# A four-layer hybrid trunk on eight cores: the mixer's pieces placed otherwise in the steps

**Trace summary.** One profiled execution on the slowest core, in us unless ns is written; L12 is line 12 of the kernel. 1 busy time (PEld: TensorE's weight loads), 2 busy tenths in 40 slices (PEclk: granted clock), 3 DMA queues, 4 the chain that ended last, 5 costly groups with the idle time before them and its releaser, 6 DMA issues.

```text
span 4126.9 us, 51985 instructions; the slowest of 8 cores (4083.8 to 4126.9 us)
## 1 busy us (share of the span) xinstructions
PE 3338.3 (81%) x17280; PEld 1412.6 (34%) x17280; DVE 2082.5 (50%) x3513; ACT 1711.8 (41%) x2681; POOL 509.5 (12%) x928
## 2 busy tenths in 40 slices
PE   4486978879698796978969788796987969788698
PEld 2132433334233332433424333342433323333243
DVE  7455453565536455356554535445663553535543
ACT  5535343444434344343453434434443443433432
POOL 2010111111011010111101011010111101111000
PEclk8688888988888888888988888888898988888898
DMA  6565967749576684866848577584865848567466
GB/s 114 124 116 92 162 107 128 130 90 162 102 140 116 115 159 87 162 119 114 142 94 161 106 132 126 101 164 92 141 130 110 149 92 154 103 108 132 93 122 127
DMA packets 186434, 507.31 MB, mean 123 GB/s; under 512 B 52480, under 2 KB 57664, under 8 KB 179264
## 3 DMA queue, kind: packets, MB, share of 16 engines
q0 software_dynamic: 131312, 387.21, 58.8%
q1 hardware_dynamic: 54864, 116.78, 8.4%
HBM read 837.59 MB, written 53.48 MB: 216 GB/s over the span
## 4 chain that ended last, share of the span: by engine, by line
PE 62%; ACT 12%; DVE 12%; issue 9%; DMA 3%; SPq 0%; DVEq 0%; ACTq 0%; POOLq 0%
PE ps L296 62%; DVE fcv L909 2%; ACT rstd L611 2%; ACT L626 2%; DVE Pst L909 2%; ACT L623 2%; ACT fcv L611 2%; DMA ring<-w_down 1%; ACT SQ L611 1%; DVE PT L901 1%; DVE Am L909 1%; ACT XB L611 1%; DVE yS L909 1%; ACT cyb L866 1%; DVE XB L909 1%
## 5 line engine op out<-in xcount | busy, mean ns | idle before, releaser
L296 PE MATMUL ps<-Af,ring 128*128 128x512 bf16 x5632 | 1455.5, 419 | 14.9 <-DVE Af L909 7.4
L909 DVE SCALAR_TENSOR_TENSOR fcv<-ps,pp,fcv 128x511 f32<-128x511 f32 x704 | 524.8, 745 | 892.7 <-ACT cyb L866 890.7
L296 PE MATMUL ps<-Am,mring 128*128 128x512 bf16 x2816 | 739.5, 422 | 189.0 <-DVE qT L901 62.0
L296 PEld LDWEIGHTS ps<-Af,ring 128*128 128x128 bf16 x5632 | 583.8, 106 | 819.6 <-issue 393.8
L611 ACT ACTIVATE fcv<-ps,pp 128x512 f32<-128x512 f32 x352 | 272.9, 775 | 1234.0 <-PE ps L296 1228.5
L296 PE MATMUL ps<-interm,ring 128*128 128x512 bf16 x2816 | 687.2, 404 | 9.8 <-DMA ring<-w_down 9.3
L296 PEld LDWEIGHTS ps<-Am,mring 128*128 128x128 bf16 x2816 | 291.0, 106 | 622.2 <-issue 450.5
L901 DVE TENSOR_TENSOR XB<-XB,ps 128x1024 f32<-128x1024 f32 (+1 forms) x192 | 165.8, 865 | 600.9 <-PE ps L296 598.2
L611 ACT ACTIVATE SQ<-XB 128x512 bf16<-128x512 f32 (+1 forms) x192 | 143.3, 768 | 739.9 <-DVE XB L901 685.5
L1304 POOL DMA_DIRECT2D ring<-w_up x352 | 187.3, 532 | 1975.3 <-PE ps L296 1931.3
L296 PEld LDWEIGHTS ps<-interm,ring 128*128 128x128 bf16 x2816 | 288.7, 103 | 386.3 <-issue 192.2
(11 more groups left out here) (198 smaller groups left out, 2628.7 us busy)
## 6 DMA issues: line engine op xcount, KB each, us to landing
ring<-w_up POOLq DMA_DIRECT2D x352, 512.0 KB, 6.4
ring<-w_down POOLq DMA_DIRECT2D x128, 704.0 KB, 8.1
mring<-w_in POOLq DMA_DIRECT2D x288, 256.0 KB, 7.6
mring<-w_out POOLq DMA_DIRECT2D x128, 256.0 KB, 4.8
xs<-XB SPq DMA_DIRECT2D x48, 512.0 KB, 8.2
XB<-xs SPq DMA_DIRECT2D x12, 2048.0 KB, 11.1
XB<-x SPq DMA_DIRECT2D x8, 2048.0 KB, 11.9
hm<-interm SPq DMA_DIRECT2D x15, 1024.0 KB, 10.3
```

The lines of the kernel that those rows point to most:

```text
L296: return e.matmul(out, lhsT=lhsT, rhs=rhs, start=start, stop=stop, skip_group_check=True, **kw)
L909: return e.scalar_tensor_tensor(out=out, in0=in0, scalar=scalar, in1=in1, op0=op0, op1=op1)
```

**Starting point.**

| what | value |
|---|---|
| time, median of 3 runs | 4113.35 us (4088.11 to 4349.59) |
| the profiled execution's own time | 4128.52 us |
| its span (the slowest core) | 4126.9 us |
| spans of the eight cores | 4083.8 to 4126.9 us |
| PE busy | 3338.3 us (81%) |
| DVE busy | 2082.5 us (50%) |
| ACT busy | 1711.8 us (41%) |
| POOL busy | 509.5 us (12%) |
| chain that ended last | PE 62%, ACT 12%, DVE 12%, issue 9%, DMA 3% |

**Task.**

```python
def gla_mixer(q, k, v, g, gk_low, w_gk_up, b_gk, norm_g):
    ...
    gk = jax.nn.log_sigmoid((gk_low @ w_gk_up + b_gk).astype(f32)) / GLA_GATE_NORM
    ...
    o = (o_intra + o_inter).transpose(0, 2, 3, 1, 4).reshape(B, L, H, DV)
    o = rmsnorm(o, norm_g).reshape(B, L, H * DV).astype(q.dtype)
    return o * jax.nn.silu(g)

def conv_ffn(h, w_up, conv_w, conv_b, w_down):
    up, gv = jnp.split(h @ w_up, 2, axis=-1)
    up = causal_dwconv(up, conv_w, conv_b)
    return (jax.nn.gelu(up) * gv) @ w_down
...
    for l in range(DEPTH):
        h = rmsnorm(x, attn_norm[l])
        q, k, v, g, gk_low, s5_u, rg_x, rg_gate = jnp.split(h @ w_in[l], splits, axis=-1)
        y_gla = gla_mixer(q, k, v, g, gk_low, gla_w_gk_up[l], gla_b_gk[l], gla_norm[l])
        y_s5 = rmsnorm(s5_mixer(...), s5_norm[l])
        y_rg = rmsnorm(rglru_mixer(...), rg_norm[l])
        x = x + jnp.concatenate([y_gla, y_s5, y_rg], axis=-1) @ w_out[l]
        h = rmsnorm(x, mlp_norm[l])
        x = x + conv_ffn(h, w_up[l], mlp_conv_w[l], mlp_conv_b[l], w_down[l])
    return rmsnorm(x, final_norm)
```

**Modification.** Every engine's order of work in a slot changes, and the arithmetic nearly stays. On ScalarE and VectorE the mixer's piece of a step comes ahead of the up tile's eviction and convolution. The pieces get other steps: the recurrence's gates go from steps 7 and 8 to 4 and 6, the output gates g1 to g3 to steps 10 and 11, the GLA scores from steps 13 to 16 to steps 12 to 15, VectorE's state chain from steps 14 to 17 to steps 13 to 16, `gla_out` of the first pair from step 18 to 17. The recurrence keeps its decay in `rstd`; its square is taken on ScalarE, and 1 + 2^-23 in `one_up` takes the place of the clamp 0.9999995. `rot_in` and `gate` use other buffers. In slot -1 the tables and the norms are placed between the mixer's pieces in other steps, and the norm of block 2 is made like the later blocks' norms, in the tail of that slot and the first steps of the next. The diff, cut to its core:

```diff
+    SET_DVE = {21: ('b',), 22: ('xr',), 23: ('xi',), 24: ('a',), 25: ('er',), 26: ('ab',), 27: ('ei',)}
+    SET_PE = {24: ('wh0', 'wh1'), 25: ('wh2', 'wh3'), 28: ('kt0',), 29: ('kt1',)}
+    SET_ACT = {25: ('wh0', 'wh1', 'sin'), 26: ('wh2', 'wh3'), 27: ('cos',), 29: ('kt0', 'kt1')}
+    SET_DVE_0 = {1: ('a',), 4: ('er',), 5: ('ab', 'ei')}
+    SET_PE_0 = {2: ('wh0', 'wh1'), 3: ('wh2', 'wh3'), 6: ('kt0',), 7: ('kt1',)}
+    SET_ACT_0 = {3: ('wh0', 'wh1'), 4: ('wh2', 'wh3'), 5: ('sin', 'cos'), 7: ('kt0',), 8: ('kt1',)}
...
                 vproj(n, 1, M0)
+                act(n, 'e1')
+                gates(n, 0)
             elif s == 5:
                 act(n, 'v0')
                 vproj(n, 2, M1)
+                act(n, ('ti', 0))
+                s5_in(n)
+            elif s == 6:
                 act(n, 'v1')
                 vproj(n, 3, M0)
-                s5_in(n)
-            elif s == 6:
+                act(n, 'v2')
+                proj(n, 'q0', M1)
+                dve(n, ('i', 3))
+                gates(n, 1)
...
             elif s == 10:
+                dve(n, 'k1')
+                proj(n, 'g1', M0)
+                dve(n, 'g0')
+                proj(n, 'g2', M1)
                 dve(n, 'y0')
                 ktrans(n)
             elif s == 11:
-                dve(n, 'g3')
+                dve(n, 'g1')
+                proj(n, 'g3', M0)
+            elif s == 12:
                 act(n, 'yb')
                 for kk in range(2):
+                    dve(n, 'g%d' % (2 + kk))
                     for k in range(2):
-                        ins = mm(B(M0 + kk), wglu[:, k, kk * 128:(kk + 1) * 128], y2b[:, k, :], k == 0, k == 1)
+                        ins = mm(B(M1 - kk), wglu[:, k, kk * 128:(kk + 1) * 128], y2b[:, k, :], k == 0, k == 1)
                     mx_pe.did(ins, n, 'glu%d' % kk)
+                act(n, 'kt')
+                dve(n, 'y1')
+                scores(n, 0, 0)
             elif s == 13:
+                dve(n, ('P', 0, 3))
+                scores(n, 0, 1)
+            elif s == 14:
                 act(n, 'sqs')
                 for nm, b, q in (('nr', M0, 0), ('ns', M1, 2)):
                     for i in range(2):
                         ins = mm(B(b), onesb[:], SQ[:, q + i, :], i == 0, i == 1)
                     mx_pe.did(ins, n, nm)
-                act(n, 'kt')
-                scores(n, 0, 0)
-            elif s == 14:
-                dve(n, ('P', 0, 3))
-                scores(n, 0, 1)
-            elif s == 15:
-                act(n, 'ex')
-                act(n, ('R', 0, 3))
-                pv_inter(n, 0, 0)
                 dve(n, ('P', 0, 7))
                 scores(n, 1, 0)
-            elif s == 16:
+            elif s == 15:
+                act(n, 'ln')
                 act(n, ('R', 0, 7))
+                pv_inter(n, 0, 0)
                 pv_inter(n, 0, 1)
                 dve(n, ('P', 1, 3))
                 scores(n, 1, 1)
-            elif s == 17:
-                act(n, ('so', 0))
+            elif s in (16, 19):
+                p = (s - 16) // 3
+                act(n, ('so', p))
                 dve(n, ('P', 1, 7))
                 for hl in range(2):
                     ins = mm(B(M2 + hl), onesb[:], SQ[:, 4 + hl, :], True, True)
-                mx_pe.did(ins, n, ('ss', 0))
+                mx_pe.did(ins, n, ('ss', p))
             elif s == 18:
                 act(n, ('R', 1, 7))
                 dve(n, ('f', 0, 1))
                 pv_inter(n, 1, 0)
                 pv_inter(n, 1, 1)
...
+        def rg_tanh(n, k):
+            l = n // 4
+            for i, (nm, c0, dst) in enumerate((('gr', PP_RBA, rstd[:, k, :]), ('gi', PP_RBX, U(n, 6 + k, 7 + k)[:, 0, :]))):
+                pe(n, (nm, k))
+                mx_act.did(act(dst, B(M2 + i), AF.Tanh, scale=0.5, bias=pcol(l, c0 + k)), n, (('tr', 'ti')[i], k))
+
+        def gate_tanh(n, i):
+            pe(n, 'g%d' % i)
+            if i >= 2:
+                dve(n, 'g%d' % (i - 2))
+            mx_act.did(act(U(n, i % 2, i % 2 + 1)[:, 0, :], B(M1 - i % 2), AF.Tanh, scale=0.5), n, 'tg%d' % i)
 
         def states(n, p, lo, hi):
...
             elif s == 3:
                 evict(n, 'rx1', rx[:, 1, 3:515], M0)
                 exp_set()
+                if n >= 1:
+                    e.wait_ge(n1_dve.h, n1_dve.end(n - 1))
                 if n >= 2:
-                    e.wait_ge(n1_dve.h, n1_dve.end(n - 2))
                     e.wait_ge(xst_l.h, xst_l.after(4 * min(n - 1, 12)))
                 if n >= 14:
                     e.wait_ge(out_l.h, out_l.after(n - 13))
-                if n == 1:
-                    e.wait_ge(pn_dve.h, pn_dve.end(3))
                 for p in range(2):
...
                 dve(n, ('c', 0, 3))
                 mx_act.did(e.copy(out=xcb[:, 0, :], in_=xc[:, 0, :]), n, 'xb0')
...
+            elif s == 7:
+                rg_tanh(n, 1)
+                evict(n, 'v3', vtok[:, 3, :], M0)
+            elif s == 8:
                 exp_set()
                 own(n, ('tr', 1))
                 for k in range(2):
-                    mx_act.did(act(U(n, k, k + 1)[:, 0, :], U(n, k, k + 1)[:, 0, :], AF.Exp, scale=rgc[:, l, k:k + 1], bias=rgc[:, l, k:k + 1]),
-                               n, 'a%d' % k)
-                dve(n, 'a2')
-                mx_act.did(act(U(n, 2, 4), U(n, 2, 4), AF.Ln, scale=-1.0, bias=1.0), n, 'lq')
+                    mx_act.did(act(rstd[:, k, :], rstd[:, k, :], AF.Exp, scale=rgc[:, l, k:k + 1], bias=rgc[:, l, k:k + 1]), n, 'a%d' % k)
+                own(n, 'a1')
+                mx_act.did(act(U(n, 2, 4), rstd[:], AF.Square), n, 'a2')
+                own(n, 'a2')
+                mx_act.did(act(U(n, 2, 4), U(n, 2, 4), AF.Ln, scale=-1.0, bias=one_up), n, 'lq')
                 own(n, 'lq')
                 mx_act.did(act(U(n, 2, 4), U(n, 2, 4), AF.Exp, scale=0.5), n, 'xq')
                 gelu_set()
+            elif s == 9:
+                gate_tanh(n, 0)
             elif s == 11:
                 dve(n, 'y1')
...
+            elif s == 13:
                 for kk in range(2):
                     pe(n, 'glu%d' % kk)
-                    mx_act.did(act(U(n, 4 + kk, 5 + kk)[:, 0, :], B(M0 + kk), AF.Tanh, scale=0.5, bias=pcol(l, PP_BGLU + kk)), n, 'tl%d' % kk)
-            elif s == 13:
-                dve(n, 'rm')
-                mx_act.did(act(SQ[:, 0:2, :], xc[:], AF.Square), n, 'sqr')
+                    mx_act.did(act(U(n, 4 + kk, 5 + kk)[:, 0, :], B(M1 - kk), AF.Tanh, scale=0.5, bias=pcol(l, PP_BGLU + kk)), n, 'tl%d' % kk)
+                states(n, 0, 0, 4)
...
             for s in range(NQ):
-                if s == 0 and t > 0:
+                if s == 0 and t >= 0:
                     n1_square(t - 1, 7)
+                if n < NB:
+                    mix(n, s)
+                if s == 1 and t >= 0:
+                    n1_rstd(t - 1)
                 if t >= 0 and s < NJ:
                     j, l = s, t // 4
                     if j >= 3:
@@ -858,37 +868,23 @@
                     elif t > 0:
                         e.wait_ge(ff_dve.h, ff_dve.at(t - 1, ('tt', 21)))
                     else:
-                        e.wait_ge(pn_dve.h, pn_dve.end(3))
+                        e.wait_ge(pn_dve.h, pn_dve.end(2))
                     e.wait_ge(ff_pe.h, ff_pe.at(t, ('u', j)))
                     ff_act.did(act(fcv[j % 3][:], B(ubank(j)), AF.Identity, scale=pcol(l, PP_MCW + 44 + j), bias=pcol(l, PP_MCB + j)), t, ('a', j))
                     if t > 0 and j == 0:
...
-                        pn_rstd((s - 1) // 6)
+                    at = SET_ACT_0 if t < 0 else SET_ACT
+                    if t < 0 or (n % 4 == 3 and n // 4 < 3):
+                        for w in at.get(s, ()):
+                            setup((n + 1) // 4, w)
+                    if t < 0 and s in (9, 15):
+                        pn_square((s - 3) // 6)
+                    if t < 0 and s in (11, 17):
+                        pn_rstd((s - 5) // 6)
                 if t >= 0 and s < NJ:
...
+        def q_scale(n, p):
+            act(n, 'eq')
+            pe(n, 'q%d' % p)
+            mx_dve.did(tt_(qT[:, p, :], B(M1 - p), U(n, 0, 2)[:, p, :], ALU.mult), n, 'q%d' % p)
+
+        def k_scale(n, p):
+            act(n, 'ek')
+            pe(n, 'k%d' % p)
+            mx_dve.did(tt_(kT[:, p, :], B(M1 - p), U(n, 4, 6)[:, p, :], ALU.mult), n, 'k%d' % p)
 
         def chain(n, p, hf):
...
             l = n // 4
             act(n, ('gex', p))
-            if p == 1:
-                own(n, ('fm', 0, 1))
+            own(n, ('fm', 0, 1) if p else ('S', 1))
...
+            elif s == 11:
+                gate(n, 1)
+                gate(n, 2)
+                mx_dve.did(tt_(xc[:], U(n, 2, 4), rgT[:], ALU.mult), n, 'rm')
             elif s == 12:
-                mx_dve.did(tt_(xc[:], U(n, 2, 4), rgT[:], ALU.mult), n, 'rm')
+                gate(n, 3)
+            elif s == 13:
+                chain(n, 0, 0)
                 act(n, 'tl1')
```

(115 more changed lines are left out.)

271 lines of the change are left out of this document (95 added, 176 removed), and 8 rows, old and new, of the table mx_pe.

**Effect.** Change in run time: -11.8%.

The changed kernel takes 3631.76 us (median of 4 runs, 3596.91 to 3773.78) against 4100.73 us before (4 runs). The ratio is 0.8816, with a 95% interval of 0.876 to 0.8871. The profiled execution took 3596.91 us, with spans of 3574.2 to 3595.1 us on the eight cores. Some medians in this document include executions in which one die ran at a lower clock; the ratios leave them out, so kernels are compared by ratios and, where there is none, by the profiled executions.

What follows compares the result with a forecast made beforehand. TensorE was taken to set the end, with nearly all its waits in the mixer steps. Gains of 340, 60 and 20 us, together 420, less 30 for new waits, gave 4113 - 390 = 3720 us, range 3570 to 3900.

Steps and rivals of the forecast that it cites:

- The main cause: Mixer steps: VectorE and ScalarE take the up tile's part first; TensorE waits 252.3 us for the state chain, 131.6 for Am.
- The idle time of TensorE: Mixer steps of 15 middle slots: 34.4 us idle each, 516 us, two thirds (340 us) to go; first slot 20 us.
- The two windows that were multiplied by 15: Middle slot's mixer steps: 18.3 + 16.1 us of TensorE idle time, against 1.7 us in a stretch without mixer waits.
- the 8.03 us one: Middle slot: TensorE's wait after finishing its tile, because the Pst chain starts late.
- the 1.77 us one: Middle slot: TensorE's wait read as the one at the next such place after the 8.03 us.
- The clock: Matmuls after stalls, 15 slots: granted clock from 0.77 to 0.87 saves 5 us a slot, 75 us, of which 60 counted.
- The new waits: Up tile's part, now later in VectorE's queue, makes some new waits: 30 us taken off the gain.
- The way to the other side: In-order mixer pieces hold up the Gelu chain, 10 us in each of 15 slots: about 4260 us; slower by over 2%: 0.03.

**Why the prediction held, and where its terms were off.**

The forecast was 3720 us with a range of 3570 to 3900 us. The change brought the kernel from 4100.73 to 3631.76 us, a ratio of 0.8816, so the direction and the range held, and the likeliest value was 88 us too high.

**The main cause.** TensorE stood still in the mixer steps because ScalarE and VectorE took the up tile's part first, which depends on TensorE's newest matmuls, and only then the mixer's piece, on which TensorE's next one waited. Putting the piece in front on both engines, with every piece in its old step, gave a ratio of 0.9137 (0.9069 to 0.9205) by itself. Undoing it in the changed kernel gave 0.9334 instead of 0.8816. The prediction named this cause, and the run that isolates it bears it out. It needs both engines: in the old kernel, in front on VectorE alone gave 0.9626, and in front on ScalarE alone (with the square of the recurrence's decay moved to ScalarE) a span of 4159.9 us on a core that took 4083.8 us before. In the changed kernel, taking it back on ScalarE alone gave 0.9265, nearly all that taking it back on both costs. The prediction spoke of both engines together and did not see that one alone could cost time.

**The second cause, under-weighed.** The prediction treated the new steps of the pieces as part of the reordering and gave them no term. With the old order they alone (and the new first slot) gave 0.9334, and on top of the order they take the ratio from 0.9137 to 0.8816. The prediction took a mixer piece's inputs to be a step old; where they are not, the order cannot help. VectorE's first state chain (its states are Pst) used to stand behind two norms that need a late result of ScalarE. TensorE waited there for 8.04 us before, still 6.86 us with the order changed alone, and not at all in the changed kernel, where a wait of 3.58 us for weights stands one tile earlier. Two other waits were for results made in the step that needs them. Those for Am, the mixer's output that VectorE writes, took 134.6 us on core 1 before, 106.5 us with the order alone, 40.8 us with the new steps alone; those for xcb, which ScalarE writes for the S5 output gate, 84.9, 78.2 and 0.7 us. The two parts overlap, since both take away waits for the state chain: 252.0 us for Pst on core 1 became 125.1 us by the order alone and 52.2 us by the new steps alone.

**The idle time of TensorE.** The step said: a middle slot has 34.4 us of idle time in its mixer steps, 516 us in 15 slots, of which two thirds go, 340 us, and 20 us in the first slot, less 30 us for new waits, net 330 us. On core 1 idle time fell from 885.3 to 521.0 us, by 364.3 us. The 15 middle slots, from the first up tile to that of the last slot, before and after (us, busy of PE, PEld, DVE, ACT, POOL, clock, DMA share, GB/s):

```profile
221.56:3939.84 3718.28, 2982.89 (x16121) 1284.31 (x16122) 1888.26 (x3185) 1551.36 (x2446) 461.62 (x851) 0.91 0.69 124
```

```profile
198.64:3435.46 3236.82, 2834.46 (x16122) 1261.67 (x16123) 1873.55 (x3178) 1576.48 (x2465) 461.84 (x851) 0.95 0.79 143
```

Idle time there fell from 735.4 to 402.4 us, by 333.0 us. The other 31.3 us went in the first slot, which ended 23 us earlier (the first up tile started at 221.6 us before and at 198.6 us after). So the sum was nearly right in size, but for the middle slots in part by luck. The two windows that were multiplied by 15 held only part of a slot's idle time, and of the 735.4 us 45% went, not two thirds. The two thirds already allowed for new waits, so the 30 us took them off twice. One reading was off too: the wait that follows the 8.03 us one at the next chain is 2.06 us, and the 1.77 us one comes after it.

**The clock.** The step said: 60 us, from raising a granted clock of 0.77 behind the stalls to 0.87, that of a stretch that hardly waited. On core 1 PE busy time for the same 17,280 matmuls fell from 3198.5 to 3062.4 us, so the higher clock (0.90 to 0.94) gave 136 us. This is the mis-sized term. Its 0.87 was read on core 5, whose mean clock in that profile was 0.866, against 0.902 on core 1. The same two stretches on core 1:

```profile
420.00:480.00 60.00, 54.55 (x251) 23.97 (x250) 16.93 (x28) 16.37 (x24) 7.39 (x14) 1.00 0.91 167
...
600.00:660.00 60.00, 44.53 (x221) 18.01 (x218) 27.89 (x58) 25.97 (x47) 4.44 (x9) 0.80 0.46 72
```

From 0.80 to 1.00 the same working gives 8.9 us a slot and 134 us in 15 slots. That it meets the 136 us so closely is chance, as it still rests on one window, and the changed kernel runs at 0.94 and not 1.00 in the mixer steps that were read on its slowest core. TensorE's timeline on core 1 of the kernel before shows how the clock falls:

```profile
599.84 0.40 PE L296 MATMUL ps<-qT,kT 64*128 64x128 bf16 x4 [8.04 <-DVE Pst L909]
...
600.53 5.14 PE L296 MATMUL ps<-Af,ring 128*128 128x512 bf16 x16
...
609.05 0.29 PE L296 MATMUL ps<-qT,kT 64*128 64x128 bf16 x4 [2.06 <-DVE Pst L909]
...
609.56 5.30 PE L296 MATMUL ps<-Af,ring 128*128 128x512 bf16 x16
```

Behind 8.04 us of standing still, an up tile took 5.14 us at a granted clock of 0.70, so a part of it ran at the lower of the two levels, 1.2 GHz, and a part at 2.4 GHz. At a granted clock of 1.00 the tile at the same place in the changed kernel took 3.63 us. The Trainium skill, "TensorE: Matmul & The Clock Gate", section "Part 1: The HAM clock gate", says that a monitor sets the clock by how busy TensorE has been recently, at half or at full rate; the trace agrees, with 5.14 us against 3.63 us for the same 16 matmuls. The loss is no fixed price of one stall, though. Behind a stall of 2.06 us and some small matmuls the tile took 5.30 us, more than behind 8.04 us, and in the changed kernel a tile behind a wait of 3.58 us took 6.26 us. What the fewer stalls gave back is seen in the sum alone: 364.3 us less idle time, and 136 us less in the matmuls.

**The new waits.** The prediction expected them from the up tile's part, now later in the queues, and put them at 30 us. On core 1 TensorE's waits for the up tile's product rose from 3.4 to 42.3 us, but they are not the largest. TensorE waits 81.4 us for the S5 rotation, which had no row before, and 56.4 us for the up projection's weights, 3.7 us before. With the order changed alone neither of these two has a row; with the new steps alone they are 53.4 and 24.0 us. So they come with the new steps, and not with a faster TensorE by itself. Why the rotation is late was not looked into. For the weights, the trace of the changed kernel shows it, TensorE and GpSimd on core 1 in the same slot:

```profile
495.95 3.61 PE L307 MATMUL ps<-Af,ring 128*128 128x512 bf16 x16
...
517.70 6.26 PE L307 MATMUL ps<-Af,ring 128*128 128x512 bf16 x16 [3.58 <-DMA ring<-w_up]
```

```profile
509.19 0.53 POOL L1312 DMA_DIRECT2D mring<-w_out  x1 [5.10 <-PE ps L307]
509.71 1.07 POOL L1312 DMA_DIRECT2D ring<-w_up  x2
```

The first tile is that of step 10. Its buffer, one of three, is free at 499.6 us, and the load for step 13 goes into it. But GpSimd issues that load at 509.7 us only, since ahead of it in its program stands a load of mixer weights (w_out) that waits for TensorE's last output gate (g3). The new steps moved that gate from step 9 to step 11, and GpSimd's program kept its place for the load. In a middle slot of the kernel before, the load for step 13 went out 0.6 us after its buffer was free. The loads of 512 KB also take longer to land, 7.6 us in the median against 6.4 us, while the kernel moves the same 507.31 MB. No run moved GpSimd's load, so what it would give is open.

What is still left of the old cause shows VectorE's timeline in the changed kernel, on the slowest core, in the step to which the norms went and the next:

```profile
534.71 1.25 DVE L905 SCALAR_TENSOR_TENSOR Pst<-Pst,gsc,ps 128x128 f32<-128x128 f32 x3
536.50 1.41 DVE L905 SCALAR_TENSOR_TENSOR Am<-xc,pp,rstd 128x512 bf16<-128x512 f32 x2 [0.55 <-ACT rstd L620]
537.84 1.41 DVE L905 SCALAR_TENSOR_TENSOR Am<-yS,pp,rstd 128x512 bf16<-128x512 f32 x2
...
542.99 1.69 DVE L905 SCALAR_TENSOR_TENSOR Pst<-Pst,gsc,ps 128x128 f32<-128x128 f32 x4
```

The third chain, the norms (2.8 us) and an up part stand in one row, with no pause longer than 0.9 us; the last chain ends at 544.7 us, and TensorE, which waits for it, goes on at 544.82 us, after 3.82 us of idle time. This wait comes once in a slot, 57.5 us in all on core 1.

**The way to the other side** was that a mixer piece in front could hold up the up tile's Gelu chain, at 4260 us. With both engines changed it came about only in small part, as the 42.3 us of waits for the up tile's product. With the piece in front on ScalarE alone something of the kind outweighed the gain, at 4159.9 us on core 1: VectorE's waits for ScalarE's eviction of the up tile rose from 878.6 to 1223.5 us, and TensorE's for the up tile's product from 3.4 to 47.9 us.

Open is which of the moved pieces carries how much of the second cause, since the new steps were not taken apart, how much of the clock's gain comes with the idle time by itself, and how much of the loss with ScalarE alone is the moved square.

**What to carry to other kernels.**

In a software pipeline on engines that work in order, put the work whose inputs are a step old in front of the work that needs the newest result, and do so on all engines that pass results to one another; on one engine alone it gave 3.7% or cost 1.9%, on both 8.6%. Then look for what the order cannot mend, a piece that starts with a late input of another engine ahead of what the bottleneck waits for, and move it to a later step. When the bottleneck's stalls fall, count its clock as a term of its own, and read it on a core whose mean clock is not below the others'. When a piece moves to another step, look through every engine's program for what waits on it, the one that issues loads too: here a load behind such a wait went out 10 us late, and the waits for up-projection weights rose from 3.7 to 56.4 us on core 1.

**What the runs showed of the hardware.**

The granted clock of a program on all eight cores rose with fewer stalls, from 0.902 to 0.940 on core 1, and a 60 us stretch with 56.75 us of matmul was granted 1.00. The window of the changed kernel's slowest core:

```profile
3480.00:3540.00 60.00, 56.75 (x257) 25.28 (x263) 36.57 (x65) 23.43 (x49) 8.97 (x17) 1.00 0.92 150
```

A core with more PE busy time need not be slower by as much. In the profile of before, core 5 had 3338.3 us of PE busy time at a clock of 0.866 and core 1 3198.5 us at 0.902, a difference of 139.8 us, but their spans differ by 43.1 us. The slower matmuls partly filled idle time: core 5 had 788.6 us of it and core 1 885.3 us.
